# A diffusion backbone on eight cores: norms, tables and first loads in another order, and the norm's mean and its square formed by ScalarE out of PSUM

## The diff under test

Norms: the first norm's tile 0 is summed two products earlier, and its application begins in the block of `wo` of tile 1 instead of tile 2; ScalarE forms mean and its square from PSUM, before it turns to the next tile's copies and squares; the sums of the layer's last norm tile stand behind the k products of tile 1 of the next layer, not of tile 0. Tables: of the eight loads of `load_em` for the second head pair, four stay between the q evictions and four go into the first head pair's attention. Loads: in layer 0 the modulation products begin four half-blocks later and the third and fourth MLP weights are asked for earlier; at the start, x of tiles 1 to 4 waits for v's weights instead of k's. In the last layer ScalarE instead of GpSimd applies gain and shift. The `plan` of banks and scratch slots follows the same order.

```diff
--- before.py
+++ after.py
@@ -46,7 +46,8 @@
             "gc0": ("A0", "A1"), "cp0": ("A3",), "gc1": ("A4", "A2"), "cp1": ("A5",), "wo": ("U0", "U1", "U2", "U3")}
 W1_UNITS = (("A0", "A1", "A4", "A2"), ("U2", "U3", "G0", "G1"))
 MOD_UNITS = {1: ("M1", "M2", "G6", "M0"), 2: ("M0", "M1", "G6", "M2"), 3: ("M1", "M2", "G6", "M0")}
-MOD_AT = 4
+MOD_AT = (8, 4, 4, 4)
+LOADS_AT = ((3, 5, 11, 13), (5, 7, 13, 15), (5, 7, 13, 15), (5, 7, 13, 15))
 W2_UNITS = (("A3", "A5", "U0", "U1"), ("G2", "G3", "G4", "G5"))
 NPB, NPT, NSC = 5, 6, 6
 DVE_TILES = (2, 3)
@@ -200,27 +201,22 @@
 def norm_blocks(nt):
-    blocks = [("wo", n) for n in range(2, nt)] + [("w1", 0), ("w1", 1)]
+    blocks = [("wo", n) for n in range(1, nt)] + [("w1", 0), ("w1", 1)]
     for k in range(nt - 1):
         blocks += [("w2", k), ("w1", k + 2)]
-    halves = [(j, 4 * h) for j in range(nt) for h in range(2)]
-    out = {blocks[0]: halves[0:2]}
-    for b, h in zip(blocks[1:], halves[2:]):
-        out[b] = [h]
-    return out
+    return dict(zip(blocks, [(j, 4 * h) for j in range(nt) for h in range(2)]))
 def norm_chunks(nt, block, c):
-    halves = norm_blocks(nt).get(block, [])
-    if len(halves) == 2:
-        return [(halves[c // 4][0], halves[c // 4][1] + c % 4)]
-    return [(j, c0 + c) for j, c0 in halves if c < 4]
+    half = norm_blocks(nt).get(block)
+    first = 4 if block == ("wo", 1) else 0
+    return [(half[0], half[1] + c - first)] if half and first <= c < first + 4 else []
 def mod_halves(l, k):
-    j = k - MOD_AT
+    j = k - MOD_AT[l]
     return (j // 2, j % 2) if l + 1 < DEPTH and 0 <= j < 24 else None
...
@@ -648,7 +643,7 @@
                 loaded(*ww[0], *ww[1])
             e.wait_ge(*at("g1", l, t, 7))
             for oc in range(8):
-                if norm is not None and oc == 4:
+                if norm is not None and oc == (2 if norm == 0 else 4):
                     ln_sums(l, 1, norm)
                 mm = group(("wo", l, t, oc), TN[t], ww[oc // 4], lambda w, kc: w[:, (oc % 4) * 128:(oc % 4) * 128 + 128],
                            lambda w, kc: g1v(t, kc))
@@ -705,7 +700,7 @@
             tiles = full_tiles(l)
             kvt = kv_tiles(l)
             for n, (t, nk) in enumerate(kvt):
-                kv(l, t, nk, n == len(kvt) - 1, full_tiles(l - 1)[-1] if n == 0 and l else None)
+                kv(l, t, nk, n == len(kvt) - 1, full_tiles(l - 1)[-1] if n == 1 and l else None)
             for hp in range(4):
                 for t in tiles:
                     q_group(l, hp, t, hp == 3 and t == tiles[-1])
@@ -780,8 +775,8 @@
                     e.wait_ge(*at("psg", "q", l, hp, t))
                     e.activation(out=QA[:, hp, tok(t)], in_=ps("q", l, hp, t)[:, 0:TN[t]], func=AF.Identity).then_inc(
                         *sig("act_out", ("q", l, hp, t), ("psg_read", "q", l, hp, t)))
-                    if n < 4:
-                        load_em(l, 1, 2 * hp + n)
+                    if hp == 2 and n < 4:
+                        load_em(l, 1, n)
             starts = [b for b in range(nb) if steps[b][5] and steps[b][1] == 0] + [nb]
             for b in range(nb + 3):
                 if b >= 3 and steps[b - 3][6]:
@@ -816,10 +811,10 @@
                     else:
                         e.activation(out=prob, in_=pair, func=AF.Exp, scale=SCALE).then_inc(
                             *sig("act_out", ("e", l, b), ("psg_read", "s", l, b)))
-                    if 1 <= hp < 3:
-                        at_b = b - starts[hp]
-                        if at_b % 2 == 0 and at_b < 16:
-                            load_em(l, hp + 1, at_b // 2)
+                    if hp < 3:
+                        n = (b - starts[hp]) // 2 + (4 if hp == 0 else 0)
+                        if (b - starts[hp]) % 2 == 0 and n < 8:
+                            load_em(l, hp + 1, n)
         def gates(l):
             tiles = full_tiles(l)
@@ -848,6 +843,19 @@
             e.activation(out=HM[:, c, tok(t)], in_=xt(t)[:, c, :], func=AF.Identity).then_inc(*sig("act_out"))
             e.activation(out=ys, in_=xt(t)[:, c, :], func=AF.Square).then_inc(*sig("act_out", ("ys", l, which, t, c)))
+        def mean(l, which, t):
+
+            n = TN[t]
+            for x in ("mean", "nmr"):
+                freed = R["sc"].before(x, l, which, t)
+                if freed:
+                    e.wait_ge(*at(*(("stg_out",) if freed[0] in "kv" else ("sc_read",)), *freed))
+            e.wait_ge(*at("psg", "sum", l, which, t))
+            e.activation(out=sc("mean", l, which, t)[:, 0:n], in_=ps("sum", l, which, t)[:, 0:n], func=AF.Identity,
+                         scale=1.0 / D).then_inc(*sig("act_out", ("mean", l, which, t)))
+            e.activation(out=sc("nmr", l, which, t)[:, 0:n], in_=ps("sum", l, which, t)[:, 0:n], func=AF.Square,
+                         scale=1.0 / D).then_inc(*sig("act_out", ("mean_sq", l, which, t), ("psg_read", "sum", l, which, t)))
+
         def rstd(l, which, t):
             n = TN[t]
             buf = sc("rstd", l, which, t)
@@ -861,9 +869,11 @@
         def modulated(l, which, t, c):
             k, names = (3, ("h2", l, t)) if which == 1 else (0, ("h", l + 1, t))
+            e.wait_ge(*at("x_norm", l, which, t, c))
             if which == 2 and l + 1 == DEPTH:
+                e.activation(out=xt(t)[:, c, :], in_=xt(t)[:, c, :], func=AF.Identity, bias=cst("l2b", l * 8 + c),
+                             scale=cst("l2g", l * 8 + c)).then_inc(*sig("act_out", ("x_next", l, 2, t, c)))
                 return
-            e.wait_ge(*at("x_norm", l, which, t, c))
             e.activation(out=HM[:, c, tok(t)], in_=xt(t)[:, c, :], func=AF.Identity, bias=der(k + 1, t, c),
                          scale=der(k, t, c)).then_inc(*sig("act_out", names + (c,), names))
@@ -885,15 +895,22 @@
                     modulated(l, 1, tiles[j], chunk)
             for n, t in enumerate(tiles):
+                if n == 1:
+                    mean(l, 1, tiles[0])
+                    rstd(l, 1, tiles[0])
+                for c in range(8):
+                    norm_beside(("wo", n), c)
+                if n >= 2:
+                    mean(l, 1, tiles[n - 1])
+                    rstd(l, 1, tiles[n - 1])
                 for c in range(8):
                     ybys(l, 1, t, c)
-                    norm_beside(("wo", n), c)
-                if n:
-                    rstd(l, 1, tiles[n - 1])
             for n in range(2):
                 for c in range(8):
                     square(l, n, c)
                     norm_beside(("w1", n), c)
+                    if n == nt - 4 and c == 5:
+                        mean(l, 1, tiles[-1])
                 if n == nt - 4:
                     rstd(l, 1, tiles[-1])
             for k, (g, t) in enumerate(items):
@@ -908,10 +925,12 @@
                 for c in range(8):
                     norm_beside(("w2", k), c)
                 if g == 3:
+                    for c in range(4 if n >= 2 else 0):
+                        modulated(l, 2, tiles[n - 2], c if end else 4 + c)
                     for c in range(8):
                         ybys(l, 2, t, c)
-                        if n >= 2 and c < 4:
-                            modulated(l, 2, tiles[n - 2], c if end else 4 + c)
+                        if n and c == 5:
+                            mean(l, 2, tiles[n - 1])
                     if n:
                         rstd(l, 2, tiles[n - 1])
@@ -920,9 +939,10 @@
             tiles = full_tiles(l)
             kvt = kv_tiles(l + 1) if l + 1 < DEPTH else ()
             for n in range(max(2, len(kvt))):
-                if n == 1:
-                    rstd(l, 2, tiles[-1])
                 for c in range(12):
+                    if n == 1 and c == 4:
+                        mean(l, 2, tiles[-1])
+                        rstd(l, 2, tiles[-1])
                     if n == 0 and c < 4:
                         modulated(l, 2, tiles[-3], 4 + c)
                     if c < 8 and n < len(kvt):
@@ -1166,16 +1186,10 @@
         def ln_chain(l, which, t):
             n = TN[t]
-            mean, var, sq = (sc(x, l, which, t)[:, 0:n] for x in ("mean", "rstd", "nmr"))
-            for x in ("mean", "rstd", "nmr"):
-                freed = R["sc"].before(x, l, which, t)
-                if freed and freed[0] in "kv":
-                    e.wait_ge(*at("stg_out", *freed))
-            e.wait_ge(*at("psg", "sum", l, which, t))
-            e.tensor_scalar_mul(out=mean, in0=ps("sum", l, which, t)[:, 0:n], scalar1=1.0 / D).then_inc(
-                *sig("dve_out", ("mean", l, which, t), ("psg_read", "sum", l, which, t)))
-            e.wait_ge(*at("mean", l, which, t))
-            e.tensor_tensor(out=sq, in0=mean, in1=mean, op=ALU.mult).then_inc(*sig("dve_out", ("mean_sq", l, which, t)))
+            var, sq = (sc(x, l, which, t)[:, 0:n] for x in ("rstd", "nmr"))
+            freed = R["sc"].before("rstd", l, which, t)
+            if freed and freed[0] in "kv":
```

(36 more changed lines are left out.)

## The program it belongs to

```python
mod = (jax.nn.silu(cond) @ w_mod + b_mod)[:, None, :]
sh1, sc1, g1, sh2, sc2, g2 = jnp.split(mod, 6, axis=-1)
h = x * (1 + sc1) + sh1
q, k, v, u, bg, cg, ga, gc = jnp.split(h @ w_in, SPLIT_POINTS, axis=-1)
attn = _merge_heads(attend(_heads(q), k, v)) @ w_attn_proj        # windowed attention with a bias table
conv = (bg * _short_conv(cg * u, conv_w, conv_b)) @ w_conv_proj
mix = (jax.nn.sigmoid(ga) * attn + jax.nn.sigmoid(gc) * conv) @ w_o
x = _layer_norm(ALPHA * x + g1 * mix, ln1_g, ln1_b)
h = x * (1 + sc2) + sh2
f = jnp.square(jax.nn.relu(h @ w1 + b1)) @ w2 + b2
x = _layer_norm(ALPHA * x + g2 * f, ln2_g, ln2_b)
```

## Baseline

| | before |
|---|---|
| median of 3 runs (lowest to highest) | 3826.63 us (3826.36 to 4090.16) |
| the profiled execution, its time and its slowest core's span | 3841.43 us, 3839.9 us |
| TensorE busy | 3515.5 us, 92% |
| VectorE, ScalarE, GpSimd busy | 1981.8, 1527.6, 476.2 us |
| chain that ended last: TensorE, DMA, VectorE, ScalarE | 76%, 8%, 6%, 3% |
| a bias table (448 KB) from issue to landing, median | 5.2 us |
| TensorE's granted clock, mean of the span | 0.976 |

### Profiler output for the unedited kernel

How to read it: one execution, slowest core, us unless ns; L and a number is a source line. 1 busy time by engine, 2 the same in 40 slices (tenths; PEclk the granted TensorE clock), 3 DMA queues, 4 the chain that set the end, 5 groups by cost and what they waited for, 6 DMA issues and landing times.

```text
span 3839.9 us, 62622 instructions; the slowest of 8 cores (3812.5 to 3839.9 us)
## 1 busy us (share of the span) xinstructions
PE 3515.5 (92%) x21076; PEld 1774.6 (46%) x21392; DVE 1981.8 (52%) x3364; ACT 1527.6 (40%) x2482; POOL 476.2 (12%) x612
## 2 busy tenths in 40 slices
PE   4979998899988899899997999899998899989995
PEld 1434554555553355455553345445554335545553
DVE  2333748444563464744463445574446346484447
ACT  1475136211465712521164841431145671352123
POOL 1000003101020000311111000131012000031003
PEclk9999999999999999999998999999999999999997
DMA  9766415655154344465328343155535444242201
GB/s 220 167 123 130 67 23 73 82 75 77 22 173 109 71 105 72 69 93 85 57 47 240 90 105 61 30 85 82 87 56 178 119 98 93 43 66 45 44 1 77
DMA packets 220338, 339.64 MB, mean 88 GB/s; under 512 B 10112, under 2 KB 184192, under 8 KB 215424
## 3 DMA queue, kind: packets, MB, share of 16 engines
q0 software_dynamic: 178560, 178.80, 33.1%
q1 hardware_dynamic: 41472, 156.81, 12.8%
HBM read 455.64 MB, written 58.72 MB: 134 GB/s over the span
## 4 chain that ended last, share of the span: by engine, by line
PE 76%; DMA 8%; DVE 6%; issue 4%; ACT 3%; POOL 1%; SPq 0%; another core or an unknown queue 0%; DVEq 0%; ACTq 0%; POOLq 0%
PE PS L499 68%; DMA X<-mtab 5%; PE PS L604 4%; PE PS L579 2%; DVE X L1197 2%; DVE X L1163 1%; DMA kT_out<-SCR 1%; DMA RG<-w_in 1%; DVE X L1200 1%; PE PS L514 1%; PE PS L666 1%; PE PS L665 1%; DMA v_out<-SCR 1%; ACT X L771 1%; DMA SCR<-w_mod 0%
## 5 line engine op out<-in xcount | busy, mean ns | idle before, releaser
L499 PE MATMUL PS<-HM,RG 128*128 128x512 bf16 (+4 forms) x6474 | 1303.7, 347 | 121.1 <-DVE SCR L1175 31.6
L499 PEld LDWEIGHTS PS<-HM,RG 128*128 128x128 bf16 x6624 | 621.1, 98 | 710.8 <-issue 205.4
L875 ACT ACTIVATE ZB<-PT 128x512 bf16<-128x512 bf16 (+2 forms) x544 | 304.0, 561 | 966.8 <-DVE PT L1208 934.5
L1163 DVE SCALAR_TENSOR_TENSOR X<-PS,DER,X 128x512 f32<-128x512 f32 (+2 forms) x680 | 449.2, 666 | 456.8 <-PE PS L499 454.1
L1208 DVE TENSOR_SCALAR PT<-PS,CST 128x512 bf16<-128x512 f32 (+2 forms) x544 | 359.9, 667 | 352.7 <-PE PS L499 347.5
L499 PE MATMUL PS<-ZB,GK 128*128 128x512 bf16 (+2 forms) x2139 | 406.0, 347 | 12.1 <-DVE X L1163 4.2
L835 ACT ACTIVATE PT<-PS 128x512 bf16<-128x512 f32 (+1 forms) x272 | 144.5, 531 | 540.4 <-PE PS L499 521.6
L499 PE MATMUL PS<-ZB,RG 128*128 128x512 bf16 (+2 forms) x1610 | 327.7, 348 | 1.5 <-issue 0.2
L499 PEld LDWEIGHTS PS<-ZB,GK 128*128 128x128 bf16 x2176 | 209.4, 98 | 199.4 <-issue 15.1
L817 ACT ACTIVATE GK<-PS 128x1024 bf16<-128x1024 f32 (+2 forms) x248 | 233.6, 967 | 81.3 <-PE PS L579 81.0
L848 ACT ACTIVATE HM<-X 128x512 bf16<-128x512 f32 (+2 forms) x272 | 150.2, 552 | 241.1 <-PE PS L499 113.4
(11 more groups left out here) (119 smaller groups left out, 3581.1 us busy)
## 6 DMA issues: line engine op xcount, KB each, us to landing
X<-mtab SPq DMA_DIRECT2D x128, 448.0 KB, 5.2
RG<-w_in POOLq DMA_DIRECT2D x72, 512.0 KB, 13.8
SCR<-w_mod POOLq DMA_DIRECT2D x54, 512.0 KB, 8.1
RG<-w POOLq DMA_DIRECT2D x48, 512.0 KB, 9.1
GK<-w POOLq DMA_DIRECT2D x48, 512.0 KB, 18.2
xs<-X SPq DMA_DIRECT2D x9, 2048.0 KB, 8.4
X<-xs SPq DMA_DIRECT2D x9, 2048.0 KB, 20.8
QB<-w POOLq DMA_DIRECT2D x32, 512.0 KB, 11.1
```

The source lines that it names most:

```text
L499: mm = e.matmul(ps(*name)[:, 0:n], lhsT=lhs(w, kc), rhs=rhs(w, kc), start=(kc == 0), stop=(kc == nk - 1))
L875: e.activation(out=HID[k % 2][:, fc, 0:TN[t]], in_=pt("w1", l, g, t, fc)[:, 0:TN[t]], func=AF.Square).then_inc(*sig("act_out", ("ff", l, g ...
L1163: e.scalar_tensor_tensor(out=xt(t)[:, oc, :], in0=ps(*name)[:, 0:TN[t]], scalar=der(kind, t, oc), in1=xt(t)[:, oc, :], op0=ALU.mult, op1=A ...
```

## Expected

TensorE, busy for 92% of the span, was taken as the bound, so only ending its waits pays. Boundaries 42, `wo` 16 and layer 0 10 make 68 us off 3826.6: about 3760 us, range 3722 to 3800.

## On the chip

Run time stayed within half a per cent, up by 0.32%.

The change made the kernel slightly slower: 3835.94 us median of 15 runs against 3826.63 us for the kernel before, a ratio of 1.0032 with a 95% interval of 1.0018 to 1.0045. That is 12 us more (0.0032 x 3826.6), where 67 us less were forecast (3826.6 - 3760). The kernel before also differs by up to 9 us between the chips that were used.

The account below looks back on a forecast made before the run.

Parts of the forecast that it names:

- one way to a slower end: In attention, four moved tables hold ScalarE's exponentials: 83 us on TensorE, 3842 us in all; slower was given 0.03.
- The layer boundary: At three layer boundaries, moved sums and fewer tables between q evictions end TensorE's waits: 42 us less in sum.
- The tables' step: At each of three layer boundaries, half the tables leave the q evictions: 7 us gained, less 3 us in attention.
- The step of the sums: At each of three layer boundaries, sums behind tile 1's k products come due about when VectorE arrives: 10 us gained.
- `wo` was forecast 16 us shorter: In `wo`, the root ahead of the copies ends TensorE's 5.51 us wait, less some 2 us for squares: net 4 a layer.
- Layer 0's modulation weights: In layer 0's MLP, the weights get more time to load: 10 of the 15.2 us of waits go.
- The start: At the kernel's start, no gain or loss: counted as zero.

## Review

### Why the prediction was wrong

**The main cause: ScalarE's new order in the last MLP blocks.** These are the stretch of a layer from the first sums of its second norm to the end of its last product; stage lengths are medians of the eight cores, waits are those of core 0. The change moved the mean from VectorE to ScalarE. In `wo` it stands ahead of the next tile's copies and squares, as the change was described; in the last MLP blocks the diff puts it behind six of the tile's eight copies and squares, which themselves went behind four modulations. ScalarE works its list in order, and the modulations wait for VectorE. So the mean was read 12.3 us after the sums were done, their two PSUM banks stayed taken, TensorE waited 4.4 to 5.5 us for a bank in the last blocks of layers 1 to 3 and 11 us in layer 0, and these blocks became 35.7 us longer over the four layers. With the mean put first, the kernel went from 1.0032 to 0.9964 of the time before; with the copies also back between the modulations it went to 0.9881 (0.9837 to 0.9926), and the blocks to 47.2 to 47.5 us against 46.2 to 46.4 before and 54 to 55 after the change. The two lines of order are thus worth 0.0151, or 58 us give or take 18, by the ratios, and 47 us by the stages (31 in the blocks, 12 at the boundaries, 4 behind the last product). They turn the slower kernel into one that is 45 us faster than before, give or take 17. That in these blocks the order cost the time and not the engine is shown by the mean put back on VectorE with all other orders kept: blocks of 49.0 us in layers 1 and 2 and 0.9955 of the time before, like the mean put first on ScalarE (50.0 and 50.5 us, 0.9964). The Trainium skill, "PSUM — Partial Sum Buffer", section "Engine vs sequencer instructions", says that ScalarE's queue is strictly first in, first out; the trace agrees, with a mean that could have run at 1967.11 and started at 1979.37, right behind the sixth square.

**The step that failed: only places where TensorE had waited were looked at.** The prediction took the waits of the kernel before and asked which of them the change would end. The last MLP blocks had next to none: TensorE was busy there for 45.46 of 46.20 us in layer 1. So the prediction put them at nothing; they cost 35.7 us, since the change rewrote ScalarE's order in just these blocks. The forecast named one way to a slower end, tables that would hold the attention's exponentials for 83 us. That did not come: the four attentions took 622.5 us against 628.3 before, and with all tables back between the q evictions the kernel was 27 us slower.

**The layer boundary was forecast 42 us shorter in sum and came out at about the same length.** A boundary is the k, v and q products from the end of the last MLP blocks to the next layer's attention. At each of three the prediction counted 10 us for the moved sums of the layer's last tile and 7 us for the tables, less 3 us for tables in the attention. They took 88.8, 104.8 and 105.4 us before and 93.4, 104.2 and 102.8 after. Cut at the first q product, the two steps come apart:

| into layer 1 / 2 / 3 | before | changed |
|---|---|---|
| k and v products | 62.8 / 66.8 / 67.6 | 68.1 / 77.5 / 75.8 |
| q products | 25.4 / 37.8 / 37.6 | 25.3 / 27.5 / 26.4 |

The tables' step held in size: the q products lost 21.6 us in sum, 21 before the price in the attention had been counted, and undoing the step cost 27 us, give or take 10. But all of it lies at two boundaries; into layer 1, which the prediction had priced like the others, the kernel before had waited only 3.8 us for the mean's read and not at all for q evictions (core 4). The step of the sums gave nothing: the k and v products became 24 us longer, and with the sums alone moved back they took 221.7 us in sum instead of 221.4, and the changed kernel was no slower (1.0003 of the time before), where 30 us more would have followed from that step. The prediction also let VectorE read the last tile's mean there, a read that the change had given to ScalarE.

The wait for the bank was the visible end of a backlog: k and v evictions on ScalarE stand behind modulations, and these behind VectorE, which still applies the norm of the tile before. The timeline of core 0, in the changed kernel and then in the kernel before:

```profile
2018.53 0.60 ACT L731 ACTIVATE SCR<-PS 128x512 f32<-128x512 f32 x1 [8.50 <-DVE X L1211]
```

```profile
2006.39 0.60 ACT L736 ACTIVATE SCR<-PS 128x512 f32<-128x512 f32 x1 [8.50 <-DVE X L1197]
```

In both, ScalarE waits 8.5 us to stage a v product, until VectorE has finished applying the norm; by the kernel's plan the copy goes into the scratch slot that holds this norm's reciprocal root. Moving the sums does not touch this wait. With ScalarE's order mended in the last MLP blocks, the boundaries became 12 us shorter in sum, all of it in the k and v products (209.2 us). There the norm of the tile before starts 5.0 us into the boundary instead of 9.4 (layer 1 into 2, core 0), but that this is the reason is not shown: with the mean alone put first it started at 6.2 and the boundaries were only 2 us shorter. Another 12 us of the k and v products stay against the kernel before, with the sums in either place (209.6 us with them moved back); their cause is open.

**`wo` was forecast 16 us shorter and came out 5 us shorter.** The prediction traced TensorE's 5.51 us there to a VectorE that lags, since ScalarE forms the root only behind a tile's copies; that was right, and the wait went. But the new order puts the copies of a tile behind four modulations here too, and those wait for VectorE. In layer 1, core 0:

```profile
1544.49 0.81 ACT L877 ACTIVATE HM<-X,DER 128x512 bf16<-128x512 f32 x1 [1.62 <-DVE X L1214]
...
1545.21 0.61 ACT L843 ACTIVATE HM<-X 128x512 bf16<-128x512 f32 x1
...
1546.48 0.38 PE L660 MATMUL PS<-HM,ONES 128*128 128x512 bf16 x1 [2.06 <-ACT GK L844]
```

The sums wait 2.06 us for the first square and then for each one after it, 8.6 us in this layer where 2 us had been put down. The forecast had seen only the first tile's sums, which had moved ahead. With mean and square back on VectorE, `wo` took 301.2 us instead of the 290.2 with them on ScalarE, so here that part of the change pays.

**Layer 0's modulation weights were right in kind, and the size was 14 us, not 10.** The wait of 11 to 13 us for them is gone and that stretch of the MLP fell from 380.4 to 366.4 us. The start stayed as it was, as counted. The attention of layer 1 became 8 us shorter and the stretch behind the last product 3 us; neither was counted, and no run isolated the cause.

With ScalarE's order mended the kernel is 45 us faster than before, but that is not two thirds of the forecast come true. By the stages 31 us lie where the forecast put its 68: 11 of 42 at the boundaries, 6 of 16 in `wo`, 14 of 10 in layer 0. Another 15 lie where it counted nothing, 8 in the attention of layer 1 and 7 behind the last product. What the prediction missed above all was a new wait in a stage that had none.

### What to carry to other kernels

When a change moves a read of PSUM to another engine, look at what stands ahead of it in that engine's list and when that work can start, in every stage that has such a read, and above all where the matmul engine does not wait yet. Put the read that frees a bank first; copies between SBUF buffers can follow. A long wait at a boundary is worth its length only if no other engine is behind by as much; ask what the releaser itself was waiting for. And read a wait in every stage before you price it for all of them.

### What the runs showed of the hardware

A wait can cost TensorE more than its length. After the wait of 4.96 us behind layer 1, 24 matmuls took 7.73 us, and 24 of the same shape took 5.34 us a little later in the changed kernel:

```profile
1998.88 7.73 PE L494 MATMUL PS<-HM,RG 128*128 128x512 bf16 x24 [4.96 <-ACT SCR L856]
...
2013.35 5.34 PE L494 MATMUL PS<-HM,RG 128*128 128x512 bf16 x24
```

The granted clock accounts for most of it: it was half, 1.2 GHz, for the first 4.8 us behind the wait, in which only twelve matmuls ran (granted clock third from the right):

```profile
1998.88:2003.70 4.82, 4.82 (x12) 1.73 (x13) 4.61 (x8) 3.58 (x8) 0.13 (x1) 0.50 0.00 0
```

And VectorE slowed beside GpSimd. Its addition of two SBUF tiles took 0.69 us alone and 1.07 us when GpSimd's scaling had started 0.27 us earlier:

```profile
1536.39 0.69 DVE L1214 TENSOR_TENSOR X<-X,SCR 128x512 f32<-128x512 f32 x1
...
1538.17 0.81 POOL L1334 TENSOR_SCALAR X<-X,CST,DER 128x512 f32<-128x512 f32 x1 [32.14 <-ACT HM L877]
1538.44 1.07 DVE L1214 TENSOR_TENSOR X<-X,SCR 128x512 f32<-128x512 f32 x1
```

The Trainium skill, "SBUF — State Buffer", section "🔬 SBUF: two separate sides", says that a VectorE operation with two SBUF inputs and a GpSimd operation that reads SBUF lock each other out of a shared pair of ports, the later one for the whole of the earlier. The 0.38 us more agree in kind but not in size: from GpSimd's end at 1538.98 on, a full 0.69 us would have made 1.23 us (an estimate), and 1.07 were measured. The longer additions lie in the chain of `wo`, where each modulation waits for one.
